# A DeltaNet and expert layer on one core: early output projection, grouped router logits, biases added once per expert

## The edit

1. Front: the six chunks are normalised into six tiles at once, ahead of the modulation columns. The first head's projections stand between the steps of the gates.
2. Last scan: it carries as side work the products of heads 4, 5, 6, 0, 1, 2, 3 for output chunks 0 and 1 and the first gate row; `w_out` is loaded in three parts. Head 7 is added behind the scan. ScalarE makes both diagonals and the second gate row, which now lies in the counting part.
3. Router: the logits are made with `rw` as the stationary side, in four column groups, and summed by a second small matmul; chunks 0 and 1 are done beside the output projection. Half of the modulation of a turned chunk is made by VectorE.
4. Counting and block lists in bf16, the token number split in two parts.
5. Experts: the bias rows are made once per expert into banks 6 and 7, copied to SBUF by ScalarE, and added where the first half is evacuated, which VectorE does now instead of ScalarE. The activation uses Silu in place of Sigmoid and a product.

```diff
             for i in range(C):
                 src = ctx_sb[:, i] if i < NC else x_sb[:, i - NC]
-                if i >= 2:
-                    dve.wait_ge(fb_full[(i - 2) % 3], (i - 2) // 3 + 1)
-                    dve.wait_ge(fa_full[i % 2], (i - 2) // 2 + 1)
-                mark(V.tensor_scalar(xn[i % 2], src, stat[:, 16 + i:17 + i], None, ALU.mult))
-                if i == 1:
...
-                if i >= 1:
-                    for j in ([0, 1] if i == 1 else [i]):
-                        evac_front(j)
+                mark(V.tensor_scalar(xn[i], src, stat[:, 16 + i:17 + i], None, ALU.mult))
...
+            for i in range(C):
+                evac_front(i)
...
-            advance(projection(0, "k", "kc", "v", "vc", "q"), 99)
+            advance(projection(0, "k"), 99)
+            for i in range(C):
+                pe.wait_ge(fa_drained[2] if i // 4 else s_gcopy, 1)
+                ins = mm(bank[6][:, 32 * i:32 * i + 32], gate_rows[:, i * P:(i + 1) * P], group_sum,
+                         start=True, stop=True)
+            fstep(ins)
+            advance(projection(0, "kc", "v"), 99)
+            pe.wait_ge(s_fv, FV_G)
+            pe.wait_ge(s_pool, 9)
+            for j, (mf, mb) in enumerate(((tri[:, LE], tri[:, GE]), (tri[:, GT], tri[:, LT]), (ones[:], ones[:]))):
...
+            advance(projection(0, "vc", "q"), 99)
...
-            scan_steps(H - 1, iter(()))
+            EARLY = (4, 5, 6, 0, 1, 2, 3)
+            def out_early(i):
+                for m, h in enumerate(EARLY):
+                    if m in (0, 3):
+                        pe.wait_ge(s_wout[m // 3], 16)
+                    for j in range(2):
+                        mm(turn_banks[i][j][:], oT[:, h, i * P:(i + 1) * P], wout[:, h, j * 512:(j + 1) * 512],
+                           start=(m == 0), stop=False)
+                        yield 0.86
+            def out_side():
...
+                yield from out_early(0)
+                G1.wait(pe, 0, "dg1")
+                pb.wait_drained(pe, H - 1, "z")
+                yield from gate_row(0, 0)
+                G1.wait(pe, 0, "g1b")
+                yield from out_early(1)
+            side = out_side()
+            scan_steps(H - 1, side)
+            advance(side, 99)
             turned_out(H - 1, H, "kkA")
...
+            def logit_parts(i):
+                AT_.wait(pe, 0, ("h2T", i))
+                VT.wait(pe, 0, ("h", i))
+                for k in range(KT):
+                    g = slice(32 * (k % 4), 32 * (k % 4) + 32)
+                    ins = mm(turn_banks[i][0][g, 0:P], rw[:, k, :], h2T[i % 2][:, k, :], start=(k < 4), stop=(k >= 4))
+                PT_.done(ins, ("lr", i))
             def logits(i):
-                AT_.wait(pe, 0, ("h2T", i))
-                VT.wait(pe, 0, ("lg", i - 1) if i else ("m", 2))
-                for k in range(KT):
-                    ins = mm(bank[4][:, 32 * i:32 * i + 32], h2T[:, k, :], rw[:, k, :], start=(k == 0), stop=(k == KT - 1))
-                PT_.done(ins, ("lo", i))
+                VT.wait(pe, 0, ("r", i))
+                PT_.done(mm(turn_banks[i][1][:, 0:32], logit_rows[i], group_sum, start=True, stop=True), ("lo", i))
+            pb.wait_drained(pe, H - 1, ("o", C - 1))
+            out_proj(2, 0, 1)
+            turn(0)
+            turn(1)
+            out_proj(3, 0)
+            logit_parts(0)
+            logit_parts(1)
+            out_proj(3, 1)
+            logits(0)
+            logits(1)
+            turn(2)
+            logit_parts(2)
+            logits(2)
+            turn(3)
+            logit_parts(3)
+            logits(3)
```

```diff
 # TensorE, expert stage
+            def bias_rows_of(n):
+                pe.wait_ge(s_pick, n + 1)
+                pe.wait_ge(s_bias_now[0], n)
+                pe.wait_ge(s_bias_now[1], n)
+                for j in range(4):
+                    mm(bank[6][j * BLK:(j + 1) * BLK, :], pick_now[:], bias_gu[:, :, j * QC:(j + 1) * QC], start=True, stop=True)
+                for j in range(4):
+                    ins = mm(bank[7][j * BLK:(j + 1) * BLK, 0:QC], pick_now[:], bias[:, 2 * FF + j * QC:2 * FF + (j + 1) * QC],
+                             start=True, stop=True)
+                ins.then_inc(s_bias_full, 1)
...
                             if q == 1:
                                 ins.then_inc(s_ga, 1)
-                        pe.wait_ge(s_pick, e + 1)
-                        for j in range(4):
-                            ins = mm(bank[1][j * BLK:(j + 1) * BLK, :], pick_now[:], bias_gu[:, :, j * QC:(j + 1) * QC],
-                                     start=False, stop=True)
                         ins.then_inc(s_gu, 1)
-                    pe.wait_ge(DVb.sem, 5 * (bs + nb) + 1)
+                    bias_rows_of(e + 1)
+                    pe.wait_ge(DVb.sem, 6 * (bs + nb) + 1)
                     turn_act(bs + nb + e)
...
-                        for j in range(4):
-                            ins = mm(bank[3][j * BLK:(j + 1) * BLK, 0:QC], pick_now[:], bias[:, 2 * FF + j * QC:2 * FF + (j + 1) * QC],
-                                     start=False, stop=True)
                         ins.then_inc(s_d, 1)
 # ScalarE, expert stage
+                act.wait_ge(s_yac, bs + 1)
+                nc.scalar.activation(bias_down_now, bank[7][:, 0:QC], ACT.Copy).then_inc(s_bias_now[1], 1)
                 with act.Fori(0, nb) as i:
                     b = bs + i
-                    act.wait_ge(s_ga, b + 1)
-                    act.wait_ge(DVb.sem, 5 * b + 1)
-                    nc.scalar.activation(gu_first, bank[0][:], ACT.Copy).then_inc(s_gac, 1)
                     act.wait_ge(s_ystore, 64 * bs + 1)
                     keep(b + e + 1, i)
                     DVb.wait(act, b, "glu")
-                    nc.scalar.activation(sig, glu, ACT.Sigmoid, scale=1.702).then_inc(s_sig, 1)
+                    nc.scalar.activation(sig, glu, ACT.Silu, scale=1.702).then_inc(s_sig, 1)
+                act.wait_ge(s_bias_full, e + 2)
+                act.wait_ge(s_gac, bs + nb + 1)
+                nc.scalar.activation(bias_gu_now, bank[6][:], ACT.Copy).then_inc(s_bias_now[0], 1)
...
-                    act.wait_ge(s_da, b + 2)
-                    nc.scalar.activation(y_first, bank[2][:, 0:QC], ACT.Copy).then_inc(s_yac, 1)
 # VectorE, expert stage
+                    dve.wait_ge(s_bias_now[0], e + 1)
+                    dve.wait_ge(s_ga, b + 1)
+                    dve.wait_ge(DVb.sem, 6 * b + 1)
+                    V.tensor_tensor(gu_first, bank[0][:], bias_gu_now, ALU.add).then_inc(s_gac, 1)
                     dve.wait_ge(s_xt, b + 2)
                     scale_rows(0)
                     shift_rows(0, b + 1)
                     dve.wait_ge(s_gu, b + 1)
                     dve.wait_ge(s_gac, b + 2)
-                    DVb.done(V.tensor_tensor(gu_sum, gu_first, bank[1][:], ALU.add), "sum")
+                    DVb.done(V.tensor_tensor(glu, gu_first[:, 0:QC], bank[1][:, 0:QC], ALU.add), "sum")
                     DVb.wait(dve, b, "sum")
                     DVb.done(V.tensor_scalar(glu, glu, 7.0, None, ALU.min), "glu")
-                    DVb.done(V.tensor_scalar(lin, lin, 7.0, -7.0, ALU.min, ALU.max), "lin")
+                    DVb.done(V.tensor_tensor(lin, gu_first[:, QC:2 * QC], bank[1][:, QC:2 * QC], ALU.add), "sum2")
+                    DVb.wait(dve, b, "sum2")
+                    DVb.done(V.tensor_scalar(lin, lin, 7.0, -7.0, ALU.min, ALU.max), "clip")
+                    DVb.wait(dve, b, "clip")
+                    DVb.done(V.tensor_scalar(lin, lin, 1.0, 1.0 / 1.702, ALU.add, ALU.mult), "lin")
+                    DVb.wait(dve, b, "lin")
+                    dve.wait_ge(s_sig, b + 1)
+                    DVb.done(V.tensor_tensor(act_rows, lin, sig, ALU.mult), "act")
                     scale_rows(1)
-                    dve.wait_ge(s_sig, b + 1)
-                    DVb.done(V.tensor_tensor(sig, glu, sig, ALU.mult), "m")
                     shift_rows(1, b + 1)
-                    DVb.wait(dve, b, "m")
-                    DVb.done(V.scalar_tensor_tensor(act_rows, lin, 1.0, sig, ALU.add, ALU.mult), "act")
                 with dve.Fori(0, nb) as i:
                     b = bs + i
+                    dve.wait_ge(s_da, b + 2)
+                    dve.wait_ge(s_yc, b + 1)
+                    V.tensor_tensor(y_first, bank[2][:, 0:QC], bias_down_now, ALU.add).then_inc(s_yac, 1)
```

More of the change, by code:

```diff
@@ L156, in trunk @@
         decays = sb("decays", [P, 72, H])
+        logit_rows = [decays[:].rearrange("p c h -> p (c h)")[:, i * P:(i + 1) * P] for i in range(NL)]
+        counting = sb("counting", [P, 2, P], BF16)
+        group_sum = sb("group_sum", [P, 32])[:]
         convc = sb("convc", [P, 120])
@@ L174, in trunk @@
         y_first = af(1536, QC)
+        bias_down_now = af(1792, QC)
+        bias_gu_now = sqj[:, 8:8 + 2 * QC]
         gu_sum = af(3072, 2 * QC)
@@ L358, in trunk @@
-        for i in range(NL):
-            v_tags += [("lg", i), ("top", i), ("topi", i)]
```

(144 more changed lines are left out.)

217 lines of the change are left out of this document (93 added, 124 removed).

## The computation

```python
h = modulate(rmsnorm(x, g_mix), shift1, scale1)
y = gated_deltanet(h_ctx, h)                     # 8 heads, chunks, both directions; ends with @ w_out
x = x + gate1 * y
h = modulate(rmsnorm(x, g_ffn), shift2, scale2)
logits = h @ router_w + router_b
top_v, top_i = top_k(logits, 4); gates = softmax(top_v)
# for each block of tokens of one expert e
gu = xb @ w_gu[e] + b_gu[e]
x_glu = minimum(gu[:, :f], 7); x_lin = clip(gu[:, f:], -7, 7)
act = x_glu * sigmoid(1.702 * x_glu) * (x_lin + 1)
y_e = act @ w_down[e] + b_down[e]
x = x + gate2 * sum_k(gates_k * y_e)
out = rmsnorm(x, final_g)
```

## The kernel as it stood

| what | us |
|---|---|
| median of 3 executions | 2203.2 |
| lowest and highest | 2200.77, 2207.69 |
| the profiled execution's own time | 2205.76 |
| its span | 2203.6 |
| TensorE matmuls busy | 1826.6 (83%) |
| VectorE busy | 837.6 (38%) |
| ScalarE busy | 604.9 (27%) |
| GpSimd busy | 484.8 (22%) |

### Its profile

One profiled execution on the slowest core, in us unless ns is written; L12 is line 12 of the kernel. 1 busy time (PEld: TensorE's weight loads), 2 busy tenths in 40 slices (PEclk: granted clock), 3 DMA queues, 4 the chain that ended last, 5 costly groups with the idle time before them and its releaser, 6 DMA issues.

```text
span 2203.6 us, 45578 instructions
## 1 busy us (share of the span) xinstructions
PE 1826.6 (83%) x16061; PEld 1005.4 (46%) x16062; DVE 837.6 (38%) x2146; ACT 604.9 (27%) x1177; POOL 484.8 (22%) x749
## 2 busy tenths in 40 slices
PE   4689899989999877858889997989988798898880
PEld 2466767757677664432333342343333243333330
DVE  1446666666666653231222221222222122222226
ACT  3232222322223220212233322323322223233231
POOL 4342623525335140000111110111111011111113
PEclk8799999999999987868999998999999899999995
DMA  9312202022020015219997969889689959979985
GB/s 312 107 65 77 63 14 76 1 75 67 10 76 26 32 77 228 119 58 405 392 406 295 351 246 409 333 341 365 265 350 406 408 203 369 378 285 402 406 322 193
DMA packets 144026, 496.47 MB, mean 225 GB/s; under 512 B 13264, under 2 KB 56345, under 8 KB 111129
## 3 DMA queue, kind: packets, MB, share of 16 engines
q1 hardware_dynamic: 119346, 455.03, 53.5%
q0 software_dynamic: 8256, 27.40, 3.7%
q10 hardware_dynamic: 16391, 13.60, 1.9%
HBM read 481.43 MB, written 22.94 MB: 229 GB/s over the span
## 4 chain that ended last, share of the span: by engine, by line
PE 65%; DVE 12%; DMA 12%; issue 6%; ACT 2%; SPq 1%; POOL 1%; ACTq 0%; DVEq 0%; POOLq 0%
PE psum L1829 17%; PE psum L1853 13%; PE psum L1515 7%; DMA ring<-in_moe_w_gu 5%; DMA a_front<-xs,tok_now 5%; PE psum L1569 3%; PE psum L1745 2%; PE psum L1576 2%; PE psum L1525 2%; PE psum L1786 2%; PE psum L1802 2%; PE psum L1584 1%; DMA ys<-a_front 1%; PE psum L1669 1%; DVE ring L1016 1%
## 5 line engine op out<-in xcount | busy, mean ns | idle before, releaser
L1829 PE MATMUL psum<-ring,a_front 128*32 128x512 f32 x5056 | 588.7, 605 | 52.5 <-issue 25.6
L1853 PE MATMUL psum<-ring,a_front 128*32 128x256 f32 x5056 | 326.7, 418 | 11.6 <-POOL a_front L649 10.7
L1829 PEld LDWEIGHTS psum<-ring,a_front 128*32 128x32 f32 x5056 | 154.8, 111 | 381.0 <-issue 338.2
L1515 PE MATMUL psum<-a_front,ring 128*128 128x512 f32 (+1 forms) x640 | 266.4, 534 | 6.3 <-ACT ring L724 4.1
L1853 PEld LDWEIGHTS psum<-ring,a_front 128*32 128x32 f32 x5056 | 176.4, 120 | 147.3 <-issue 67.1
L630 POOL COPY tok_now<-tok_of 32x1 uint32 (+1 forms) x81 | 14.4, 178 | 811.0 <-PE psum L1786 647.1
L891 ACT ACT_TABLE_LOAD x79 | 101.4, 1283 | 275.8 <-PE psum L1829 275.8
L585 POOL TENSOR_TENSOR ring<-ring,lvl 128x384 f32<-128x384 f32 x96 | 108.2, 1127 | 309.8 <-DVE ring L1049 309.8
L1394 DVE TENSOR_TENSOR a_front<-a_front,psum 128x256 f32 x79 | 33.3, 421 | 349.5 <-PE psum L1858 343.1
L1380 DVE TENSOR_TENSOR a_front<-a_front,psum 128x512 f32<-128x512 f32 x79 | 54.3, 688 | 278.5 <-PE psum L1836 278.5
L1515 PEld LDWEIGHTS psum<-a_front,ring 128*128 128x128 f32 x640 | 114.1, 203 | 51.8 <-issue 36.1
(11 more groups left out here) (284 smaller groups left out, 2445.2 us busy)
## 6 DMA issues: line engine op xcount, KB each, us to landing
ring<-in_moe_w_gu SPq DMA_DIRECT2D x128, 2048.0 KB, 16.1
ring<-in_moe_w_down SPq DMA_DIRECT2D x64, 2048.0 KB, 22.9
ring<-in_ada_w SPq DMA_DIRECT2D x12, 2048.0 KB, 10.1
ring<-in_gdn_w_in SPq DMA_DIRECT2D x32, 512.0 KB, 4.2
ys<-a_front ACTq DMA_DIRECT2D x316, 32.0 KB
ys<-in_x POOLq DMA_DIRECT2D x1, 8192.0 KB, 32.4
ring<-in_gdn_w_out SPq DMA_DIRECT2D x1, 4096.0 KB, 14.0
x_sb<-in_x ACTq DMA_DIRECT2D x1, 2048.0 KB, 8.8
```

The lines of the kernel that those rows point to most:

```text
L1515: ins = mm(b[:, 0:n_tok], win[:, q, k, :], hT[:, k, lo:lo + n_tok], start=(k == 0), stop=(k == KT - 1))
L1829: ins = mm(bank[q // 2][j * BLK:(j + 1) * BLK, :], xT[:, 2 * q + k, :], w[:, k, :, j * QC:(j + 1) * QC], start=(q % 2 == 0 and k == 0), st ...
L1853: ins = mm(bank[2 + q][j * BLK:(j + 1) * BLK, 0:QC], act_now[:, 4 * q + k, :], w[:, k, j * QC:(j + 1) * QC], start=(k == 0), stop=(q == 0 ...
```

## Expected

It took the touched stages as bound by TensorE or chains where it waits, only stretches of the expert stage by the weight stream. 17 + 34 + 23 + 36 = 110 us gave 2093 us, between 2060 and 2130.

## Timing with the edit

New time over old: 0.9567, so faster.

| what | before | after |
|---|---|---|
| median, us | 2205.44 | 2110.62 |
| lowest and highest, us | 2200.77, 2209.49 | 2103.59, 2113.97 |
| span of the profiled execution, us | 2203.6 | 2101.9 |

The ratio is 0.9567, with a 95% interval of 0.9534 to 0.9599: 95 us faster, 88 to 103. Both medians are of four executions. The two profiled executions lie 101.7 us apart, so what the traces give a stage adds up to slightly more than the medians do.

A forecast was written before the change was run, and what follows sets the result against it.

The forecast's parts named there:

- the expert stage: Experts: bias rows made once per expert save 56 us over 79 blocks, the activation wait some 8 us; 36 us counted net.
- The front: Front, before the head loop: 11 us from normalising ahead plus 6 us less idle around the gates, 17 us gained.
- The term for normalising all chunks ahead: Front: VectorE's normalisations leave the chain between the turns of chunks; 11 us gained.
- The gates and the first head's projections: Front: projections fill TensorE's idle time around the gates; 6 us gained.
- The last scan and the projection: Last scan, output projection: 24 us of products move into the scan, 14 us of gate rows behind it go; net 34 us.
- all 28 us: Last scan: 24 us of products and 4 us of gate row go inside, lengthening it by only about 4 us.
- Routing: Last product to last logits: 31 us shrink to about 13, gaining 18; bf16 counting and lists gain 5; 23 us together.
- The last term: Expert stage: experts with two blocks or fewer give their gain back to the weight stream; 36 us counted net.

## Afterwards

### Why the prediction was right in its range and off in its terms

The kernel went from 2205.4 to 2110.6 us, 95 us; 110 us had been predicted, in a range that held it. The main cause of the outcome is that chains in which TensorE waited were filled or shortened outside the expert stage: by the traces, which lie 102 us apart, 34 us came before the last scan, 27 us from the scan and the output projection, 24 us from routing, and only 16 us from the expert stage. Undoing one part at a time agrees: with the front's normalisation put back the kernel took 2133.1 us, with the last scan emptied of side work 2133.8 us, and with the old expert stage 2126.8 us. No run undid the routing part or the order of the first projections; their shares are read from the traces alone. That the sum came so close is partly luck: the prediction was 17 us too low up to the last scan, and 7 us and about 20 us too high in the scan and the expert stage.

**The front: predicted 17 us, measured 31 us, and 3 more in the head loop.** The term for normalising all chunks ahead was mis-sized, 11 us for what measured 20 us in the run that put it back. Eleven is about what the four normalisations in the chain of the kernel before take (0.67, 2.44, 2.98 and 5.79 us, 11.9 in all). What the term left out is that TensorE turned each of the last four chunks only behind its normalisation, 1.98 us each in the chain. With all chunks ready it turns them while others are evacuated, and 7.5 us of turning left the chain too. TensorE's clock over this stretch was 0.50 before and 0.83 after.

The long normalisations are themselves stalls. That VectorE instruction takes 0.74 us on its own; it took 2.51, 3.06 and 5.87 us when a GpSimd instruction was already running, and ended just behind it. Normalising earlier moved it to where GpSimd is idle. The Trainium skill ("SBUF — State Buffer", section "SBUF: two separate sides") states that GpSimd and VectorE, where VectorE is in a two-port mode or has two SBUF inputs while GpSimd reads SBUF, exclude each other for a whole instruction, and that the later one blocks. The rows fit this: the evacuations of VectorE, which read PSUM, took 1.37 us for four with GpSimd busy or idle. The traces don't show the mode of an instruction, and no run moved GpSimd's work alone.

The gates and the first head's projections took 45.1 us before and 35.6 after, 10 us less in place of 6. With the normalisation put back they took 38.7 us, so about 6 us are the new order and about 3 us came with the earlier normalisation, behind which the clock was 1.00 and not 0.92; a single trace of each kernel shows this. The 3 us within the head loop, which the change doesn't touch, stay unexplained.

**The last scan and the projection: predicted 34 us, measured 27 us.** The prediction moved output products and a gate row into the waits of the last scan. The mechanism was right, in a stronger form: the prediction had the scan 4 us longer at a full clock, and it got 4.6 us shorter. With the scan emptied again it went back from 33.1 us at a clock of 1.00 to 38.7 us at 0.55. What failed is that all 28 us would fit in the scan: 12 products (10.3 us) were left behind it, then TensorE waited 3.5 us for the router's bias, whose load is issued only there, and the 4 products of head 7 ran in 5.4 us behind this wait, 1.34 us each at a clock of 0.68, against 0.86 us at 1.00 in the scan.

**Routing: predicted 23 us, measured 24 us.** From the last product of the projection to the last logits 31 us became 15, where 13 had been expected, and from there to the first rows of a block 28 became 20.

With half the weight bytes per ring slot (the other half keeps older weights, all matmuls stay), so that no wait for weights was left, the kernel with the old expert stage took 2081.4 us and with the new one 2032.1: 49 us. In their traces the stage shrank by 58.5 us, of which 14.4 are the wait at an expert's end (3.03 to 2.58 us, 32 times), 10.3 the bias products between 47 blocks, 9.5 those of the down pass and 22.3 down passes that kept their clock; 2 us are left over, and 5.9 went back to a later start. Four more bias groups in the old stage's wait, which is added work, made that kernel 14 us faster (2067.2 us). With all the bytes 8 of 32 down passes kept their clock in the kernel before and 15 in the changed one.

The last term was also mis-sized: the prediction had the weight stream and the waits around it take back 28 us of 64. With all the bytes the same exchange of stages was worth only 14 to 18 us of 49, so they take back 31 to 35. In the pair with all the bytes TensorE's waits for weights grew from 21.8 to 38.2 us, those for gathered rows from 8.6 to 11.5, and 6.4 us of waits for VectorE's shifted rows are new, as the first halves are evacuated there now. These waits add up to 26 us; the rest isn't traced to one of them.

### What to carry to other kernels

Price an instruction of a pipelined engine by when the next one starts, not by its busy time. Work moved into a chain of waits may shorten the chain itself, as it did here by keeping the clock up: the last scan took 38.7 us without side work and 33.1 us with it. Before counting a stage's saving, look at what else the stage waits for: here a stream of 12 MB per expert took back about two thirds of it. And when steps of a chain move out of it, count the steps that waited for them as well.

### What the runs showed of the hardware

A VectorE instruction of 128 x 1024 float32 from SBUF to SBUF took 0.74 us alone and 5.87 us when it was issued 0.67 us behind a GpSimd instruction of 5.98 us.

TensorE's granted clock was 0.55 over a whole scan of 38.7 us in which the engine was busy for 25.2 us in short pieces, and 1.00 with side products between them (28.9 us busy of 33.1). It was 0.50, its lower level, over the 30.7 us in the front in which TensorE turned chunks for 11.5 us between waits.

After an idle time of 1.8 to 2.6 us it fell to about half for a part of some down passes and not of others. Of 24 passes without a second wait behind the turn 20 lost it at 2.63 us of idle time, 13 at 1.77 us, and 7 at 2.07 us with a bias group just ahead of the idle time. With a second wait of 1.34 us, 8 of 8 lost it at 2.63 us and in the new stage, and 7 of 8 at 1.77 us. What decides it within one kernel was not tested.
